# Expert weights read in runs of 8 KB a partition, with the contraction index of the chunk transposes laid out to match

**Profiler page.** How to read it: one execution, slowest core, us unless ns; L and a number is a source line. 1 busy time by engine, 2 the same in 40 slices (tenths; PEclk the granted TensorE clock), 3 DMA queues, 4 the chain that set the end, 5 groups by cost and what they waited for, 6 DMA issues and landing times.

```text
span 914.6 us, 12692 instructions
## 1 busy us (share of the span) xinstructions
PE 804.1 (88%) x4083; PEld 669.8 (73%) x4083; DVE 586.0 (64%) x703; ACT 501.8 (55%) x612; POOL 196.0 (21%) x158
## 2 busy tenths in 40 slices
PE   3989999999999899999999912999999999999950
PEld 2988888888887688888878811777777777777740
DVE  3346787776967623322223385779788788888857
ACT  5346547565575322222222561678777787777843
POOL 4012343624435100000010033111121111211013
PEclk9999999999999999999999965999999999999985
DMA  5551231212211233333339435899999999999425
GB/s 166 194 158 47 70 87 46 70 49 69 70 53 45 68 101 102 100 103 95 92 108 356 179 118 208 276 367 377 391 376 386 373 368 395 372 394 375 155 97 224
DMA packets 132211, 175.59 MB, mean 192 GB/s; under 512 B 7656, under 2 KB 81488, under 8 KB 132192
## 3 DMA queue, kind: packets, MB, share of 16 engines
q1 hardware_dynamic: 126144, 153.33, 49.2%
q0 software_dynamic: 3744, 13.63, 3.9%
q10 hardware_dynamic: 2304, 8.39, 2.2%
HBM read 158.55 MB, written 16.78 MB: 192 GB/s over the span
## 4 chain that ended last, share of the span: by engine, by line
PE 52%; issue 22%; DVE 12%; ACT 5%; DMA 3%; POOL 3%; SPq 2%; ACTq 1%; DVEq 0%; POOLq 0%
PE pj L1523 13%; PE pj L1774 11%; PE s_ps L1811 10%; PE pj L1511 3%; DVE e_lo L1402 2%; PE s_ps L1564 2%; PE o_ps L1588 2%; POOL gated_sum L641 2%; DVE lru_w L1223 2%; PE o_ps L1589 1%; ACT e_hi L923 1%; PE pj L1608 1%; PE pj L1613 1%; DVE resid L1452 1%; DMA chunk_rows_x<-n_rows,chunk_rows_now 1%
## 5 line engine op out<-in xcount | busy, mean ns | idle before, releaser
L1402 DVE TENSOR_TENSOR e_lo<-e_raw,e_hi 128x2048 fp32r<-128x2048 f32 x99 | 222.8, 2289 | 32.5 <-ACT e_hi L923 32.4
L923 ACT ACTIVATE e_hi<-e_raw 128x2048 fp32r<-128x2048 f32 x99 | 187.3, 1915 | 21.7 <-PE s_ps L1811 11.1
L1075 DVE TENSOR_TENSOR w_lo<-w_raw,w_hi 128x1024 fp32r<-128x1024 f32 x71 | 94.9, 1346 | 88.0 <-ACT w_hi L723 87.6
L723 ACT ACTIVATE w_hi<-w_raw 128x1024 fp32r<-128x1024 f32 x72 | 74.8, 1052 | 82.6 <-PE pj L1523 68.1
L1523 PE MATMUL pj<-nT_hi,w_hi 128*128 128x512 f32 x256 | 101.9, 398 | 0.6 <-DVE w_lo L1075 0.6
L1774 PE MATMUL pj<-e_hi,chunk_xT_hi 128*128 128x512 f32 x256 | 101.0, 395 | 1.6 <-DVE chunk_xT_lo L1408 1.6
L1523 PE MATMUL pj<-nT_lo,w_hi 128*128 128x512 f32 x256 | 101.3, 396 | 0.0
L1774 PE MATMUL pj<-e_hi,chunk_xT_lo 128*128 128x512 f32 x256 | 100.8, 394 | 0.0
L1523 PE MATMUL pj<-nT_hi,w_lo 128*128 128x512 f32 x256 | 100.7, 393 | 0.0
L1774 PE MATMUL pj<-e_lo,chunk_xT_hi 128*128 128x512 f32 x256 | 100.5, 393 | 0.0
L668 POOL DMA_INDIRECT chunk_rows_x<-n_rows,chunk_rows_now x18 | 18.7, 1040 | 250.6 <-PE pj L1762 248.9
(11 more groups left out here) (328 smaller groups left out, 1696.4 us busy)
## 6 DMA issues: line engine op xcount, KB each, us to landing
e_raw<-in_moe_w_gate_dram SPq DMA_DIRECT2D x34, 1024.0 KB, 7.5
e_raw<-in_moe_w_up_dram SPq DMA_DIRECT2D x33, 1024.0 KB, 8.1
e_raw<-in_moe_w_down_dram SPq DMA_DIRECT2D x32, 1024.0 KB, 8.4
w_raw<-in_w_in_dram SPq DMA_DIRECT2D x88, 256.0 KB, 3.4
y_rows<-chunk_y ACTq DMA_DIRECT2D x16, 512.0 KB, 7.0
y_rows<-rec SPq DMA_DIRECT2D x8, 512.0 KB, 5.4
w_raw<-in_w_attn_branch_dram SPq DMA_DIRECT2D x16, 256.0 KB, 3.9
w_raw<-in_w_rec_branch_dram SPq DMA_DIRECT2D x16, 256.0 KB, 2.9
```

What stands on the lines that cost most here:

```text
L723: nc.scalar.activation(w_hi[s][:, :, :], w_raw[s][:, :, :], ACT.Copy).then_inc(w_hi_ok[s], 1)
L923: nc.scalar.activation(e_hi[j % CONV][:, :], e_raw[j % RAW][:, :], ACT.Copy).then_inc(e_hi_ok, 1)
L1075: V_.tensor_tensor(w_lo[s][:, :, :], w_raw[s][:, :, :], w_hi[s][:, :, :].bitcast(F32), ALU.subtract).then_inc(w_lo_ok[s], 1)
L1402: V_.tensor_tensor(e_lo[j % CONV][:, :], e_raw[j % RAW][:, :], e_hi[j % CONV][:, :].bitcast(F32), ALU.subtract).then_inc(e_lo_ok, 1)
```

**Starting point.**

| what | before |
|---|---|
| median of 3 runs | 912.38 us |
| profiled execution, span | 914.6 us |
| PE / DVE / ACT busy, share of the span | 88% / 64% / 55% |
| 620 to 860 us: PE busy in four stretches of 60 us | 56.27, 56.12, 56.76, 56.30 us |
| granted TensorE clock in these four | 1.00 each |
| DMA share in these four | 1.02, 1.02, 1.01, 0.92 |
| queue 1: packets, MB | 126144, 153.33 MB |
| median us to landing of a 1 MB load: gate, up, down | 7.5, 8.1, 8.4 |
| stores of `chunk_y` (one a chunk) | 16 |

**Task.**

```python
n2 = rms_norm(h, norm_ffn_g[l]).reshape(-1, D_MODEL)          # 512 x 1024
h = h + hierarchical_moe(n2, w_group[l], b_group[l], w_router[l], b_router[l],
                         moe_w_gate[l], moe_w_up[l], moe_w_down[l]).reshape(h.shape)
...
for e in range(N_EXPERTS):                                    # 16
    hdn = jax.nn.silu(x2 @ w_gate[e]) * (x2 @ w_up[e])        # 1024 -> 512
    out = out + gates[:, e:e + 1] * (hdn @ w_down[e])         # 512 -> 1024
```

**Modification.** Contraction row p*K + k now lies on partition p (K is 8 for gate and up, 4 for down), so what a partition takes of a 1 MB unit is one run of 8 KB; before it was four runs of 2 KB (gate, up) or two of 4 KB (down). The transposes of the token rows and of the hidden rows take every 8th and every 4th column to match. A strided slice of the hidden rows spans both halves, so the transposes of either half wait for both halves of the product on VectorE.

```diff
@@ load_expert_unit, on SyncE's queue
             view = (moe_w_gate, moe_w_up, moe_w_down)[which][0, bass.ds(e, 1)].rearrange(
-                "a (k p) f -> p (a k) f", p=P)
+                "a (p k) f -> p (a k) f", p=P)
@@ x_rows, on TensorE
-                last = tp(pj[:, 2 + h, (k % 4) * CHUNK:(k % 4 + 1) * CHUNK], G[odd][:, k * P:(k + 1) * P],
+                last = tp(pj[:, 2 + h, (k % 4) * CHUNK:(k % 4 + 1) * CHUNK], G[odd][:, k:D:KT],
                           ident[:, :])
@@ h_rows, on TensorE
-                pe.wait_ge(hid_ok, m + (half + 1))
+                pe.wait_ge(hid_ok, m + 2)
                 for k in range(2 * half, 2 * half + 2):
-                    last = tp(ht_ps[half][:, (k % 2) * P:(k % 2 + 1) * P], hid[:, k * P:(k + 1) * P], ident[:, :])
+                    last = tp(ht_ps[half][:, (k % 2) * P:(k % 2 + 1) * P], hid[:, k:FF:FT], ident[:, :])
```

**Estimate beforehand.** The prediction took TensorE, not the loads, to bound the expert stage. It summed 912.4 + 5.6 (later hidden transposes) + 1.5 (strided reads) - 1.0 (first gather) = 918.5 us, range 913.5 to 926.5 us.

**Effect.** The edit cost 1.5% of the run time.

The changed kernel takes 928.18 us (median of 4 runs, 921.66 to 929.19), against 912.83 us of the kernel before in the same measurement: a ratio of 1.0151, 95% interval 1.0125 to 1.0176 (the quotient of the two medians is 1.0168). A second measurement gave 928.43 against 913.12 us (ratio 1.0172, 1.0123 to 1.0221). Single runs of the kernel before lie up to 5.5 us apart, those of the changed kernel up to 9.7 us. The traces show part of that ahead of the experts: in the kernels of this study the first gather of token rows is issued between 553.6 and 558.5 us. The two profiled executions compared here are both late in this way (557.81 and 558.46 us), so their difference, 926.4 - 914.6 = 11.8 us of span, is free of it but for 0.65 us.

The account below looks back on a forecast made before the run.

Parts of the forecast that it names:

- TensorE sets the pace in the expert stage and the loads run ahead, so longer runs buy almost nothing: Expert stage, steady state: loads already wait for VectorE to free weight buffers, so longer runs gain almost nothing.
- The first gather of token rows lands sooner, 1 us gained: Start of the expert stage: the first gather, 8.87 us on the chain, shares queues with expert loads; 1 us gain allowed.
- The hidden transposes start 0.35 us later, 16 times, 5.6 us: Between up and down product: transposes wait for both VectorE halves, about 0.35 us later without slack, 5.6 us over 16 chunks.
- Strided transposes, 1.5 us allowed: Hidden transposes on the chain: strided reads may be slower; twice as long would cost 7.2 us, a fifth taken, 1.5 us.
- Sum: 912.4 + 5.6 + 1.5 - 1.0 = 918.5 us: Whole kernel: 912.4 us plus later hidden transposes 5.6 and strided reads 1.5, less 1.0 at the first gather: 918.5 us.

**Why the prediction was wrong.**

The main cause of the 15 us is the wait of the hidden transposes for both halves of the hidden product on VectorE. It acts in two ways. It delays each of 16 down products, and in some hand-overs (the time on TensorE from the end of a chunk's up product to the start of its down product) the granted TensorE clock then falls, from the 2.4 GHz level to the 1.2 GHz level, and the down product takes 7.36 us instead of 5.8; such a fall is called a drop here. With the halves cut by columns, so that each pair of transposes waits for its own half and the 8 KB loads and strided transposes stay, the kernel took 915.27 us against 914.03 (ratio 1.0005, 0.9987 to 1.0022).

The wait alone, put into the kernel before, gave 919.55 us, 5.5 of the 15 us. The rest came only where the wait meets the strided transposes and the 8 KB loads, and most of it went when TensorE was given added transposes to do while it waits (920.74 us). It is more drops: over whole executions the mean granted clock was 0.946 to 0.955 in eight runs of the changed kernel, 0.955 to 0.959 in eight runs with the wait alone. Which of the two brings the further drops, and why, was not tested.

- *TensorE sets the pace in the expert stage and the loads run ahead, so longer runs buy almost nothing.* This held. With the 8 KB loads alone the kernel took 914.01 us against 914.03. SyncE's queue, which issues the loads, waited 84 times for a free buffer before and after.
- *The first gather of token rows lands sooner, 1 us gained.* This did not come: it took 8.87 us on the chain before, 8.96 us after.
- *The hidden transposes start 0.35 us later, 16 times, 5.6 us.* This held, at a slightly smaller size. The pause before these transposes grew from 1.09 to 1.42 us in the first chunk of each pair but the first (two chunks make one pair, an iteration). With the wait alone, a pair whose clock held took 39.28 us instead of 38.64, so nearly all of it stays: 0.32 us a chunk, 5.1 us.
- *Strided transposes, 1.5 us allowed.* About right: the pair of hidden transposes takes 0.52 us on the chain instead of 0.45, which is 1.1 us over 16 chunks, and the four transposes of token rows take 0.61 us instead of 0.60. The weight load of one, median 140 ns before, takes 208 ns at every 4th column and 189 ns at every 8th (minimum, median and maximum ns, and when; first the kernel before, then the changed kernel):

```profile
L1793 PEld LDWEIGHTS pt_ps<-ident,chunk_hidden x32: 138/140/143, 584.7 to 874.0; 128*128 128x128 f32 x32
```

```profile
L1793 PEld LDWEIGHTS pt_ps<-ident,chunk_hidden x32: 195/208/220, 585.7 to 885.7; 128*128 128x128 f32 x32
```

```profile
L1762 PEld LDWEIGHTS pj<-ident,chunk_rows_x x136: 185/189/226, 567.5 to 886.2; 128*128 128x128 f32 x136
```

  The Trainium skill, "SBUF — State Buffer", section "Door 1: The DMA port swizzle", says of accesses to SBUF that "each access that crosses to a new line pays a penalty", with lines of 16 bytes. These loads agree in that they are slower, by 35 to 49%. They differ from its next words, by which a stride of 4 fp32 is still free: the loads at every 4th column are the slowest measured, and the measurement decides.
- *The step that failed: "Sum: 912.4 + 5.6 + 1.5 - 1.0 = 918.5 us".* The sum charged the later start once a chunk and took every matmul behind it at its old duration. It has no term for the clock, which the table of before gave as 1.00 in its four stretches of the stage. In the changed kernel a down product after a hand-over took 7.36 us instead of 5.8 in three pairs of one profiled execution and five of another; in the first of these drops the granted clock was 0.61 and then 0.50. Three drops are 4.7 us and five are 7.8 us, so with 5.1 + 1.1 us for the two terms above the traces show 10.9 and 14.0 of the 15.3 us between the medians; the rest is not traced to a step. With eight transposes of the identity added in the first hand-over of each pair, no drop came in the profiled execution and the changed kernel took 920.74 us against 914.03. The range of 913.5 to 926.5 us left out the measured time by 1.7 us for the same missing term.

That the sum without a clock comes so near the kernel without drops, 6.1 us forecast and 6.7 measured, is in part luck: the two costs were put 0.9 us too high, and the gain of 1.0 us that did not come made up for it.

The Trainium skill, "TensorE: Matmul & The Clock Gate", section "HAM oscillation — how this bites in real kernels", tells of a wait between bursts of matmuls that makes the clock fall, so that the next burst starts slow, each time round the loop. The traces agree in part. In the two traces of the changed kernel the drops, once begun, came again in each following pair, always in its first hand-over. But the longest single pause ahead of one is 1.42 us, TensorE waits for VectorE in it and not for a DMA, and with the wait alone the drops ended after three pairs.

What stays open is which hand-over drops first, and how many do. TensorE's idle time is 1.85 us in the first hand-over of every pair but the first (1.88 with the wait alone), yet one profiled execution of the changed kernel dropped first at 784 us and another at 701, and the kernel with the wait alone dropped at 621, 662 and 703 us and then no more.

**What to carry to other kernels.**

A layout that interleaves what two halves of an operation make joins the two: look at what the first half used to release, and cut the halves along the new layout, which here took back the loss to within the noise (915.27 us against 914.03) at no cost on VectorE. In a stage bound by TensorE, price a longer pause twice: once as time, and once as a clock that may fall behind it (here 0.32 us a chunk for the pause, and 1.56 us on top for each drop). Before rearranging loads, see who waits for them; these ran ahead of a full ring of buffers, and fewer, longer packets alone changed the time by less than the 0.2% of the interval.

**What the runs showed of the hardware.**

- Moving TensorE work within the first hand-over of a pair did not keep the clock, adding some did. Idle for 1.85 us there in two pauses, TensorE had its clock fall in 3 and 5 of 7 such pairs (the changed kernel, two executions) and in all 7 (work moved from the second pause to the first), and for 1.88 us in 3 (the wait alone); idle for 0.98 us (0.55 and 0.43, work added) or for 1.56 us (1.09 and 0.47, the kernel before) in none.
- The weight load is slower at every 4th fp32 column (208 ns) than at every 8th (189 ns), against 140 ns for consecutive ones; the VectorE product on columns taken two of four took 417 ns (median), no more than the 414 to 417 ns on consecutive ones in the other kernels.
- With 8 KB loads the stores of `chunk_y` land later, 9.0 us (median, in the changed kernel and with these loads alone) against 7.0, and 7.1 in the kernel with the wait alone. It cost nothing here: what waits for them is GpSimd's gather of `pair_rows` behind the last store, and it starts 3.5 us after that store's issue before (882.5 to 886.0) and after (894.2 to 897.7).

```profile
y_rows<-chunk_y ACTq DMA_DIRECT2D x16, 512.0 KB, 9.0
```
